# A decoder trunk on 8 cores: the order of stages written out instead of computed from tables of places

**Profile.** One profiled execution on the slowest core, in us unless ns is written; L12 is line 12 of the kernel. 1 busy time (PEld: TensorE's weight loads), 2 busy tenths in 40 slices (PEclk: granted clock), 3 DMA queues, 4 the chain that ended last, 5 costly groups with the idle time before them and its releaser, 6 DMA issues.

```text
span 1792.5 us, 32144 instructions; the slowest of 8 cores (1768.3 to 1792.5 us)
## 1 busy us (share of the span) xinstructions
PE 1529.4 (85%) x10788; PEld 859.6 (48%) x10970; DVE 1262.9 (70%) x1912; ACT 1166.7 (65%) x1776; POOL 311.3 (17%) x265
## 2 busy tenths in 40 slices
PE   5999797799899998789699888879888889888598
PEld 4444354444555555435344344544545555545345
DVE  4566578836888768836688858856677886777656
ACT  3788647826788667826388737756588875578433
POOL 1000000002342243200366600001111111111100
PEclk8999999989999999989799989989999999999699
DMA  9233730256484565655535461034867676757413
GB/s 192 34 38 43 121 48 1 35 85 81 67 118 66 91 84 87 117 139 104 129 78 112 99 119 24 1 68 56 131 115 131 117 143 122 112 125 152 114 28 110
DMA packets 230869, 162.97 MB, mean 91 GB/s; under 512 B 8547, under 2 KB 222863, under 8 KB 230646
## 3 DMA queue, kind: packets, MB, share of 16 engines
q0 software_dynamic: 114448, 80.26, 34.3%
q1 hardware_dynamic: 116262, 80.66, 16.5%
HBM read 205.65 MB, written 35.82 MB: 135 GB/s over the span
## 4 chain that ended last, share of the span: by engine, by line
PE 54%; DVE 18%; issue 11%; ACT 8%; DMA 7%; POOL 1%; SPq 1%; DVEq 1%; ACTq 0%; POOLq 0%; another core or an unknown queue 0%
PE pb L787 17%; PE pb L1097 7%; PE pb L957 6%; PE pb L1140 5%; PE pb L1261 4%; DMA wb<-ab_w_out 2%; DVE c_U L2335 2%; PE pb L776 2%; PE pb L1044 2%; DVE c_B L2273 2%; DVE hs_lm L2295 1%; DVE xnT L1888 1%; DVE c_At L2314 1%; ACT hs_S L1782 1%; DMA y_p<-yo 1%
## 5 line engine op out<-in xcount | busy, mean ns | idle before, releaser
L787 PE MATMUL pb<-xnT,wb 128*128 128x512 bf16 x2360 | 546.3, 384 | 26.9 <-DVE xnT L1888 6.7
L787 PEld LDWEIGHTS pb<-xnT,wb 128*128 128x128 bf16 x2432 | 235.0, 99 | 301.2 <-issue 41.2
L1097 PE MATMUL pb<-mixT,wb 128*128 128x512 bf16 x498 | 120.8, 401 | 13.4 <-DVE mixT L2367 8.1
L957 PE MATMUL pb<-mixT,wb 128*128 128x512 bf16 x497 | 115.2, 388 | 16.3 <-DMA wb<-ab_w_out 13.4
L1261 PE MATMUL pb<-wb,xnT 128*128 128x256 bf16 x1024 | 123.1, 281 | 1.6 <-ACT rstd L1430 1.6
L1140 PE MATMUL pb<-xnT,wb 128*128 128x512 bf16 x498 | 118.7, 379 | 2.4 <-DVE hT L2046 1.6
L1261 PEld LDWEIGHTS pb<-wb,xnT 128*128 128x128 bf16 x1024 | 102.6, 101 | 20.0 <-issue 2.0
L2415 POOL DMA_DIRECT2D wb<-c_w_in x64 | 57.3, 900 | 270.7 <-PE pb L776 142.8
L2335 DVE SCALAR_TENSOR_TENSOR c_U<-c_U,c_sce,pb 128x128 f32<-128x128 f32 x224 | 77.7, 347 | 24.0 <-DVE c_U L2335 0.9
L2046 DVE TENSOR_TENSOR hT<-hT,pb 128x1024 f32<-128x1024 f32 x32 | 39.0, 1219 | 72.4 <-PE pb L1097 70.2
L1097 PEld LDWEIGHTS pb<-mixT,wb 128*128 128x128 bf16 x512 | 51.8, 102 | 78.5 <-issue 26.7
(11 more groups left out here) (349 smaller groups left out, 3473.0 us busy)
## 6 DMA issues: line engine op xcount, KB each, us to landing
wb<-c_w_in POOLq DMA_DIRECT2D x64, 512.0 KB, 10.0
wb<-ab_w_in POOLq DMA_DIRECT2D x18, 1024.0 KB, 13.3
hs_S<-sc SPq DMA_DIRECT2D x32, 512.0 KB, 5.5
cs<-hs_S SPq DMA_DIRECT2D x32, 512.0 KB, 3.8
xin<-xp SPq DMA_DIRECT2D x4, 2048.0 KB, 14.5
wb<-ab_w_out POOLq DMA_DIRECT2D x8, 1024.0 KB, 14.4
wb<-ple_gate POOLq DMA_DIRECT2D x8, 1024.0 KB, 9.3
wb<-c_w_out POOLq DMA_DIRECT2D x8, 1024.0 KB, 11.8
```

The source lines that it names most:

```text
L787: i = T.matmul(pb[:, 512 * u:512 * u + 512], lhsT=wt[:, kc, fcol:fcol + 128], rhs=xnT[:, kc, 512 * u:512 * u + 512], start=kc == 0, stop=k ...
L957: i = T.matmul(pb[:, t0:t0 + 512], lhsT=w[:, k, (c % 4) * 128:(c % 4) * 128 + 128], rhs=mixT[:, slots[k], t0:t0 + 512], start=k == 0, stop ...
L1097: i = T.matmul(pb[:, 512 * c:512 * c + 512], lhsT=w[:, k, f0:f0 + 128], rhs=mixT[:, slot(k), 512 * u:512 * u + 512], start=k == 0, stop=k ...
```

**Timings so far.**

- time, median of 3 runs: 1791.54 us (1790.46 to 1846.46)
- span of the profiled execution, slowest core: 1792.5 us
- spans of its 8 cores: 1768.3 to 1792.5 us
- PE (matmul) busy: 1529.4 us, 85%
- DVE busy: 1262.9 us, 70%
- ACT busy: 1166.7 us, 65%
- POOL busy: 311.3 us, 17%
- chain that ended last: PE 54%, DVE 18%, issue 11%, ACT 8%, DMA 7%
- granted TensorE clock, mean of cores: 0.945 to 0.955

**Task.**

```python
def layer_ab(h, p, ...):                      # layer 0
    u = rmsnorm(h, norm_w) @ w_in             # 1024 -> 4624
    a_xc, new_ac = causal_conv(a_x, s_ac, a_conv_w, a_conv_b)
    a_y, new_ah = rg_lru(a_xc, s_ah, ...)     # 8 blocks of 128 channels
    a_out = a_y * silu(a_gate)
    xbc = silu(causal_conv(b_xbc, ...))
    y, new_bs = ssd_scan(bx4, dt, a_neg, ...) # 16 heads of 64, chunks of 128
    b_out = group_rmsnorm((y + b_d * bx4) * silu(b_z)) * b_norm_w
    h = h + concatenate([a_out, b_out]) @ w_out
    return per_layer_embed(h, p, ple_w, ple_g)  # h + sigmoid(h @ w_gate) * (p @ w_proj)

def layer_c(h, p, s_c, lb, ...):              # layer 1
    q, fx, v, gate = split(rmsnorm(h, norm_w) @ w_in, 4)   # 1024 -> 8192
    g = logaddexp(log(lb), log1p(-lb) + log_sigmoid(fx))
    k = (1.0 - lb) * sigmoid(-fx)
    o, new_c = hgrn2_scan(q * DK_C ** -0.5, k, v, g, s_c)  # S = exp(g) S + k v, o = q S
    o = o * rsqrt(mean(o * o) + EPS) * c_norm_w * silu(gate)
    h = h + o @ w_out
    return per_layer_embed(h, p, ple_w, ple_g)

y = rmsnorm(h, norm_f)
```

**Change tried.** The tables and the sorting go; the list of every phase, pass and engine is written out as a string and split. No stage, instruction, tile or semaphore of the loops is touched, and each phase has the same stages on each engine. (`g` stages of POOL, which loaded nothing by the time they came, are left out.) Places can now differ from head to head. PE's list of the c phase in pass 1 is nearly the old one; DVE's lists differ more.

```diff
-HEAD1 = {
...
-    "dve": {"B": 0.4436, "k": 0.4326, "gm": 0.4533, "hk": 0.4912, "sc": 0.777, "kt": 0.8464, "q": 0.7219, "hkv": 0.9701, "A": 1.0882, "kv": 1.315,
-            "S": 1.3387, "og": 1.5093, "fin": 1.8988},
...
-def head_order(ps, engine):
-
-
-    out = [(h + at, st, h) for h in range(16) for st, at in (HEAD0, HEAD1)[ps][engine].items()]
-    out += [(2 * p + at, st, p) for p in range(8) for st, at in (PAIR0, PAIR1)[ps][engine].items()]
...
-    return [(st, i) for _, st, i in sorted(out)]
...
-CHUNK_B = {
-    "pe": {"seg": -0.9112, "xt": -0.8379, "S": 0.1627, "yd": 0.9529, "yo": 1.0149, "yt": 3.0717},
-    "act": {"seg": -1.4678, "xt": -1.3953, "sb": 0.9151, "sq": 1.1091, "yt": 2.478},
-    "dve": {"xd": -1.4496, "w": -1.4443, "s2": -0.6615, "y1": 0.1834, "yz": 0.2901, "yn": 1.2178},
-}
...
+ORDER = {
...
+    ('b', 1, 'dve'): (
+        "dm.0 dI.0 w.0 xd.0 oa.0 s2.0 y1.0 w.1 oa.1 xd.1 yz.0 oa.2 s2.1 y1.1 oa.3 xd.2 w.2 oa.4 yz.1 s2.2 sf.0 oa.5 yn.0 w.3 xd.3 yn.1 "
+        "oa.6 oa.7 y1.2 xd.4 w.4 s2.3 yz.2 y1.3 xd.5 yz.3 yn.2 s2.4 w.5 y1.4 yn.3 s2.5 yz.4 y1.5 xd.6 w.6 yz.5 s2.6 yn.4 w.7 xd.7 y1.6 "
...
+    ('c', 1, 'dve'): (
+        "B.0 gm.0 k.0 v1.0 sc.0 hk.0 kt.0 q.0 hkv.0 A.0 kv.0 S.0 B.1 k.1 gm.1 hk.1 sc.1 og.0 q.1 kt.1 fin.0 hkv.1 A.1 kv.1 S.1 B.2 gm.2 "
+        "sc.2 k.2 v1.1 hk.2 q.2 kt.2 og.1 A.2 hkv.2 fin.1 kv.2 S.2 B.3 k.3 gm.3 sc.3 hk.3 q.3 kt.3 og.2 A.3 hkv.3 fin.2 kv.3 S.3 B.4 k.4 "
+        "gm.4 v1.2 hk.4 q.4 kt.4 sc.4 og.3 A.4 hkv.4 fin.3 kv.4 S.4 B.5 k.5 gm.5 sc.5 hk.5 q.5 kt.5 og.4 A.5 hkv.5 fin.4 kv.5 B.6 gm.6 "
+        "sc.6 S.5 k.6 v1.3 q.6 hk.6 og.5 kt.6 hkv.6 A.6 fin.5 kv.6 S.6 B.7 k.7 gm.7 hk.7 og.6 q.7 kt.7 sc.7 fin.6 hkv.7 A.7 kv.7 S.7 k.8 "
...
 }
...
+def listed(*key):
+
+    out = []
+    for word in ORDER[key].split():
+        st, *i = word.split(".")
+        out.append((st, *map(int, i)))
+    return out
...
+def head_order(ps, engine):
+    return listed("c", ps, engine)
```

More of the change, by code:

```diff
@@ L175, in weight_source @@
     return D["c_w_in"], 0, 8, col + 256 * i, 256
[L179 to L185, removed]
-}
-HEAD1 = {
[7 rows of a table removed]
[L195 to L210, removed]
-LATE_S = 16
[L212 to L218, removed]
-def head_order(ps, engine):
-    out = [(h + at, st, h) for h in range(16) for st, at in (HEAD0, HEAD1)[ps][engine].items()]
-    out += [(2 * p + at, st, p) for p in range(8) for st, at in (PAIR0, PAIR1)[ps][engine].items()]
[L225 to L232, removed]
-    return [(st, i) for _, st, i in sorted(out)]
+LATE_S = 16
 RING = 8
@@ L259, in weight_ring @@
     return out
-BLOCK_A = {
[3 rows of a table removed]
-}
[L268 to L286, removed]
@@ L287 @@
-A_USED = (("a_x", 0), ("a_g", 0), ("a_x", 1), ("b_x", 1))
-def a_order(ps, engine):
[L293 to L302, removed]
@@ L306 @@
-CHUNK_B = {
[3 rows of a table removed]
[L310 to L317, removed]
[3 rows of a table removed]
-}
-def b_order(ps, engine):
[L327 to L335, removed]
@@ L339 @@
-SEAM = {
[7 rows of a table removed]
-    },
[11 rows of a table removed]
-    },
[9 rows of a table removed]
-    },
[11 rows of a table removed]
-    },
-}
-START = {
[6 rows of a table removed]
-}
-TIMES = {"oh": range(4), "hb": range(4), "os": (1, 3), "pg": range(8), "sq": range(8), "xn": range(8), "y": range(4), "x": range(8), "sq0": range(8),
-         "xn0": range(8), "sr": range(EARLY_S), "row": range(16), "st": range(7)}
-def seam_order(ps, layer, engine):
-    out = [(at + step * c, st, u, c) for (st, u), (at, step) in SEAM[ps, layer][engine].items() for c in TIMES.get(st, (0,))]
-    return [(st, u, i) for _, st, u, i in sorted(out)]
@@ L401, in start_order @@
-def start_order(engine):
-    out = [(at + step * c, st, u, c) for (st, u), (at, step) in START[engine].items() for c in TIMES.get(st, (0,))]
-    return [(st, u, i) for _, st, u, i in sorted(out)]
+A_USED = (("a_x", 0), ("a_g", 0), ("a_x", 1), ("b_x", 1))
+ORDER = {
[60 rows of a table added]
+    ('start', 'act'): (
[62 rows of a table added]
+    ('start', 'dve'): (
[70 rows of a table added]
+}
+def listed(*key):
[4 more added lines that the diff above has]
+    return out
+def start_order(engine):
+    return listed("start", engine)
@@ L407 @@
+def a_order(ps, engine):
+    return listed("a", ps, engine)
+def b_order(ps, engine):
+    return listed("b", ps, engine)
+def seam_order(ps, layer, engine):
+    return listed("s", ps, layer, engine)
+def head_order(ps, engine):
+    return listed("c", ps, engine)
 LAST = [(0, 0), (0, 4), (1, 0), (1, 4), (2, 0), (2, 4), (2, 8), (3, 0), (3, 4), (4, 0), (4, 4), (5, 0), (5, 4), (5, 8), (6, 0), (6, 4)]
```

**Predicted.** The prediction took PE to bound the kernel, but not wholly (1529.4 of 1792.5 us busy). Gains of 11, 4 and about 1 us sum to 16 us: 1791.5 - 16 = 1776 us, range 1756 to 1794.

**Effect.** Change in run time: +2.0%.

| | before | after |
|---|---|---|
| time, median | 1791.54 us (1790.46 to 1846.46) | 1829.12 us (1827.59 to 1888.71) |
| span of the profiled execution, slowest core | 1792.5 us | 1828.1 us |
| PE busy / not busy in it | 1529.4 / 263.1 us | 1556.2 / 271.9 us |

The ratio after to before is 1.0205, 95% interval 1.0186 to 1.0224: the kernel became slower by about 2%, 36.7 us. The prediction was 1776 us.

A forecast was written before the change was run, and what follows sets the result against it.

The forecast's parts named there:

- The premise: Whole kernel: no instruction is removed or added, stages only move, so only PE's idle time (263 us) can be won.
- c_At earlier: Phase c, DVE: stage A ahead of hkv brings c_At 1.2 to 3.7 us earlier; half of 21.9 us counted, 11 us.
- Sssm in phase b: Phase b: places move by one or two; a fifth of PE's 21.3 us wait for Sssm counted, 4 us.
- seams and a: Seams between phases and phase a: a gain of about 1 us together.
- The way to lose: Later hkv delays hs_S's store and next load; on the chain in two more heads, about 2 x 12 us, leaving 1800 us.

**Why the prediction was wrong.**

The main cause: POOL's new list of the 16 heads of pass 0. It puts weight loads, which wait for PE to free a buffer, ahead of sample units that DVE and SyncE wait for. With the old list put back alone, the phase went from 335 to 313 us (307.5 in the kernel before). With the new list and the new places of DVE's sample sums (sr) put alone into the kernel before, that kernel went from 1791.5 to 1825.0 us. The heads of pass 1 took 20 us more; with their old lists put back these returned, less 4 us that the end behind them then lost. There the main part is a lower clock of PE, and which moves bring it about is mostly open.

- *The premise: the change "only moves stages, so it can win only idle time".* This step failed. Moving stages made idle time: in the heads of pass 0 PE stood idle 49.3 us instead of 25.3 and worked only 3.4 us longer. And it made slow matmuls: in the heads of pass 1 PE worked 14.1 us longer on the same matmuls, at a granted clock of 0.95 instead of 0.99 (mean of 8 cores), with 6.1 us more of idle time; with that phase's old lists put back the clock was 0.99 and the 14 us were gone. The Trainium skill, "TensorE: Matmul & The Clock Gate", section "What's actually happening", says that a gate sets the clock by how busy PE was recently; by that, PE at nearly the same total of idle time can be slower when the idle time is bunched. The trace agrees: of slices of 4 us, those in which PE worked under 2 us went from 11 to 39, and those below the full clock from 29 to 161, of some 800. "Removes and adds no instruction" was not quite so either: ACT's new order needed 177 table loads of 1.28 us instead of 192.
- *POOL was not read at all.* The sum has no term for its list, and gives no reason for that. It is busy only 17% of the span. But it issues the weight loads, and it feeds DVE one sample unit per head. A wait of POOL is a wait of whatever stands behind it: 22.8 us at one load, and then 12.9 us of PE for the input of the embedding (pin_c), whose load is behind the last unit's store on a third engine. With these two stages of POOL exchanged again (the last sample unit ahead of the load), that wait was gone and the phase 12.2 us shorter.
- *c_At earlier, because DVE does its stage A ahead of the sample update hkv: worth 11 us, half of the 21.9 us of the whole span.* Only pass 1 has hkv, and only 10.2 of the 21.9 us lay there; these fell to 1.4 us, further than forecast. Their worth did not come: with hkv put back ahead of A in seven heads of pass 1, those heads and the end together changed by 0.4 us. PE waited elsewhere: in pass 1 its waits for the sample state (hs_S) rose from 3.9 to 11.4 us.
- *Sssm in phase b, 4 us, seams and a, 1 us.* Mis-sized, on the cautious side. The wait for Sssm fell by 17.1 us (the wait for ynb at the same line took back 7.2), and the stretches outside the 16 heads of each pass became 17.8 us shorter in all (2.5 + 8.4 + 6.9). Of these 3.9 are owed to the lists of pass 1's heads, and 2.5 are within the spread between runs. No run put the lists of phase b or the seams back, so what won the rest is not shown.
- *The way to lose: the store and load of the sample state on the chain in two more heads, 24 us.* It did not come: they are on the chain once, as before, 24.5 us instead of 23.0. Slower came from elsewhere.

The range ended at 1794 us. It was built from the sizes of gains, had one way to lose, the only one of which a row was read, and left out even the 1800 us that this one was priced at.

**What to carry to other kernels.**

Before judging a new order, write down for each in-order engine what every stage waits for and who waits for it; the engine with the least work, which issues loads and feeds others, comes first. A load that waits for a buffer goes behind the small work that others need, not ahead of it. Count a hole on PE with the clock that follows it, and test a reordering phase by phase, as the parts here had different signs: the heads of the two passes lost 47.5 us, the rest won 17.8.

**What the runs showed of the hardware.**

The same matmuls took PE longer at a lower granted clock: 350.2 us at 0.95 against 336.1 us at 0.99 in the heads of pass 1. It also showed in one instruction: the 16 transposes of pin_c took 421 ns (median) after the wait of 12.9 us and 273 ns where there was no wait.

ACT's table loads depend on the order of its stages: 177 of 1.28 us instead of 192, for the same stages.

DVE and POOL held each other up. The scan c_B takes 2.28 us (median); at 498.59 us, next to POOL's units, it took 3.16 us, and the longest one 4.92 us. POOL's s_xB beside it took 3.04 us instead of 1.05. The scan's 3.16 us are its own 2.28 and the rest of POOL's s_S (498.54 to 499.59); s_xB ends at 502.58, 0.8 us after the scan does. The page "SBUF — State Buffer" of the Trainium skill, section "SBUF: two separate sides", says that a DVE operation with two SBUF inputs and a GpSimd operation that reads SBUF lock a shared pair of ports for whole instructions; by that the two would go one after the other, and these four times agree. Over pass 0 the 16 scans took 45.2 us in the new kernel and 37.6 us before, 7.6 us more without any new work. How much of the phase's 27.4 us this explains no run shows.
